# The skip term of an SSD scan: from diagonal matmuls on TensorE to an add on VectorE

### What is the reference?

```python
def ssd_scan(x, dt, a, bm, cm, h0, chunk):
    ...
    l_dec = jnp.exp(jnp.where(causal, seg, -jnp.inf)).astype(x.dtype)
    xdt = x * dt[..., None]
    cb = jnp.einsum('bclgn,bcsgn->bclsg', cm, bm)
    y_diag = jnp.einsum('bclsg,bclsge,bcsgep->bclgep', cb, l_dec, xdt)
    ...
    y_off = jnp.einsum('bclgn,bcgepn,bclge->bclgep', cm, h_in, jnp.exp(a_cum).astype(x.dtype))
    y = (y_diag + y_off).reshape(bsz, seqlen, n_heads, hd)
    return y, h_last.reshape(bsz, n_heads, hd, SSM_STATE)

def mamba_branch(...):
    ...
    y, h_last = ssd_scan(xs, dt, a, bm, cm, h0, chunk)
    y = (y + xs * d_skip[:, None]).reshape(bsz, seqlen, D_B)
    y = rms_norm(y * jax.nn.silu(z), norm_w)
    return y, h_last, new_conv
```

### What was edited?

The diagonal matrices `diagD` and their four matmuls a half go. A bf16 matrix `skipD` with d_skip on the diagonal of each of the 16 heads is built by VectorE at the start of the scan. `m_half` adds it to the product in `Mt`, after a wait for the product. The inner matmuls now each start their own sum. `ye` has one buffer in place of two.

```diff
-            for j in range(8):
-                step(nc.vector.tensor_scalar(out=diagD[:, j, :], in0=identF[:], scalar1=dsk_pp[:, j:j + 1], scalar2=None, op0=ALU.mult))
...
-        ye = [sb("ye%d" % i, (128, 512), F32) for i in range(2)]
+        ye = sb("ye", (128, 512), F32)
+        skipD = sb("skipD", (128, 16, 128), BF16)
...
                 pe.wait_ge(*read_Y[0])
-                for q in range(4):
-                    k = 4 * g + q
-                    nc.tensor.matmul(R2[:, q * 128:(q + 1) * 128], lhsT=diagD[:, k, :], rhs=xbc[f % 2][:, k, tk], start=(q == 0), stop=False,
-                                     skip_group_check=True)
                 pe.wait_ge(M_ready, 2 * t + g + 1)
...
                     ins = nc.tensor.matmul(R2[p0:p0 + 64, (q // 2) * 128:(q // 2 + 1) * 128], lhsT=xtok[f % 2][:, r, hd_ * 64:(hd_ + 1) * 64],
-                                           rhs=Mt[t % 2][:, hd_ * 128:(hd_ + 1) * 128], start=False, stop=(q == 7), skip_group_check=True)
+                                           rhs=Mt[t % 2][:, hd_ * 128:(hd_ + 1) * 128], start=True, stop=True)
...
-                M_ready.inc(nc.vector.scalar_tensor_tensor(out=M3, in0=M3, scalar=3.0e38, in1=CBm[t % 2][:, g:g + 1, :].to_broadcast([128, 8, 128]),
-                                                           op0=ALU.min, op1=ALU.mult))
+                dve.wait_ge(dve_own, dve_own.inc(nc.vector.scalar_tensor_tensor(
+                    out=M3, in0=M3, scalar=3.0e38, in1=CBm[t % 2][:, g:g + 1, :].to_broadcast([128, 8, 128]), op0=ALU.min, op1=ALU.mult)))
+
+                M_ready.inc(nc.vector.tensor_tensor(out=M3, in0=M3, in1=skipD[:, 8 * g:8 * g + 8, :], op=ALU.add))
...
             h_done.inc(nc.vector.memset(hTf[0][:], 0.0))
+            for hd_ in range(16):
+                ins = nc.vector.tensor_scalar(out=skipD[:, hd_, :], in0=identF[:], scalar1=dsk_bc[:, hd_:hd_ + 1], scalar2=None, op0=ALU.mult)
+            dve.wait_ge(dve_own, dve_own.inc(ins))
             cb_mask(0)
```

More of the change, by code:

```diff
@@ L132, in build_nc @@
         onesF = sb("onesF", (128, 128), F32)
-        diagD = sb("diagD", (128, 8, 128), BF16)
         sel = sb("sel", (32, D), BF16)
         RmB = sb("RmB", (64, 16), BF16)
-        cst = sb("cst", (128, 128), F32)
+        cst = sb("cst", (128, 144), F32)
         wdec = sb("wdec", (128, NTILES, 16), F32)
@@ L158, in build_nc @@
         snw_pp = cst[:, 8:16]
-        dsk_pp = cst[:, 16:24]
+        dsk_bc = cst[:, 124:140]
         a_bc = cst[:, 24:40]
@@ L206, in build_nc @@
         cvcs = sb("cvcs", (17, CONV), F32, esP)
-        dskB = sb("dskB", (128, 16), F32, esP)
         RmF = sb("RmF", (64, 16), F32, esP)
@@ L370, in sp_setup @@
                 ld_ws[c].inc(nc.sync.dma_start(out=WS[c], in_=w3[:, :, OV + c * 256:OV + (c + 1) * 256]))
-            for out, in_ in ((bsB, gbs.rearrange("h t -> (h t)")), (dskB, dsk), (cst[:, 24:40], alog), (cst[:, 40:56], dtb)):
+            for out, in_ in ((bsB, gbs.rearrange("h t -> (h t)")), (dsk_bc, dsk), (cst[:, 24:40], alog), (cst[:, 40:56], dtb)):
                 ld_bc.inc(nc.sync.dma_start(out=out[:, :], in_=in_.partition_broadcast(128)))
@@ L540, in dve_setup @@
             step(nc.vector.tensor_copy(out=v3(sel[:], 64), in_=RmF[0:32, :].unsqueeze(2).to_broadcast([32, 16, 64])))
-            dsk3 = dskB[:].rearrange("p (j t) -> p t j", t=2)
-            step(nc.vector.tensor_copy(out=cst[0:64, 16:24], in_=dsk3[0:64, 0, :]))
-            step(nc.vector.tensor_copy(out=cst[64:128, 16:24], in_=dsk3[64:128, 1, :]))
             dve.wait_ge(act_pro, 3)
             step(nc.vector.tensor_scalar(out=a_bc, in0=a_bc, scalar1=-1.0, scalar2=None, op0=ALU.mult))
-            for j in range(8):
-                step(nc.vector.tensor_scalar(out=diagD[:, j, :], in0=identF[:], scalar1=dsk_pp[:, j:j + 1], scalar2=None, op0=ALU.mult))
             dve.wait_ge(ld_ws[0], 32)
@@ L554, in build_nc @@
         DVE_CC = DVE_ROWS + 1 + 8
-        DVE_PRO = DVE_CC + 2 + 2 + 1 + 8
+        DVE_PRO = DVE_CC + 2 + 1
         def freed(m, n):
@@ L1420, in y_half @@
                 dve.wait_ge(E_ready, k + 1)
-                yoe_ready.inc(nc.vector.tensor_tensor(out=ye[g][:], in0=R2[:, 512:1024], in1=Et[t % 2][:, g * 512:(g + 1) * 512], op=ALU.mult))
+                yoe_ready.inc(nc.vector.tensor_tensor(out=ye[:], in0=R2[:, 512:1024], in1=Et[t % 2][:, g * 512:(g + 1) * 512], op=ALU.mult))
                 dve.wait_ge(yoe_ready, k + 1)
                 dve.wait_ge(yd_full, k + 1)
-                ydd_ready.inc(nc.vector.tensor_tensor(out=R2[:, 0:512], in0=R2[:, 0:512], in1=ye[g][:], op=ALU.add))
+                ydd_ready.inc(nc.vector.tensor_tensor(out=R2[:, 0:512], in0=R2[:, 0:512], in1=ye[:], op=ALU.add))
                 dve.wait_ge(ydd_ready, k + 1)
```

### What does the profiler show before the change?

One profiled execution on the slowest core, in us unless ns is written; L12 is line 12 of the kernel. 1 busy time (PEld: TensorE's weight loads), 2 busy tenths in 40 slices (PEclk: granted clock), 3 DMA queues, 4 the chain that ended last, 5 costly groups with the idle time before them and its releaser, 6 DMA issues.

```text
span 1317.9 us, 23728 instructions; the slowest of 8 cores (1297.9 to 1317.9 us)
## 1 busy us (share of the span) xinstructions
PE 1175.5 (89%) x7106; PEld 599.5 (45%) x7106; DVE 937.1 (71%) x1416; ACT 758.2 (58%) x1343; POOL 375.8 (29%) x266
## 2 busy tenths in 40 slices
PE   3597999999999898999679899999999999999776
PEld 3243444444444444444454344544444444455443
DVE  0468687878787787878754567777777777778643
ACT  2374656555555555554533456776777776777532
POOL 2032030302021120203311234444444444444242
PEclk9699999999999999999877688999999999999988
DMA  9999624435253534323266936575567565556132
GB/s 232 208 190 235 175 81 141 120 120 140 93 141 104 159 78 147 83 88 81 79 130 130 232 97 151 130 179 150 156 156 180 140 165 152 146 166 169 65 113 80
DMA packets 247772, 183.98 MB, mean 140 GB/s; under 512 B 121704, under 2 KB 222976, under 8 KB 247520
## 3 DMA queue, kind: packets, MB, share of 16 engines
q1 hardware_dynamic: 232638, 171.83, 46.7%
q0 software_dynamic: 13888, 10.00, 6.2%
q10 hardware_dynamic: 1122, 0.64, 0.2%
HBM read 104.05 MB, written 62.55 MB: 126 GB/s over the span
## 4 chain that ended last, share of the span: by engine, by line
PE 51%; DVE 17%; issue 14%; ACT 8%; SPq 6%; DMA 3%; DVEq 1%; ACTq 0%; POOL 0%; POOLq 0%
PE R L585 20%; PE R L1158 8%; PE MO L1248 7%; DVE acc L833 6%; PE MO L1256 4%; PE R L1179 2%; ACT junkB L1364 2%; SPq L370 2%; PE R L1190 1%; PE R L1265 1%; DMA hd<-hb 1%; DVE XR L1449 1%; DVE sA L808 1%; DMA Wv<-rd 1%; PE R L1209 1%
## 5 line engine op out<-in xcount | busy, mean ns | idle before, releaser
L833 DVE SCALAR_TENSOR_TENSOR acc<-raw,cst,acc 128x512 f32<-128x512 bf16 (+1 forms) x324 | 269.1, 837 | 92.6 <-ACT raw L733 53.0
L910 POOL TENSOR_TENSOR aTr<-mx,ug 128x512 bf16<-128x512 f32 (+1 forms) x72 | 91.3, 1268 | 407.7 <-DVE mx L871 396.1
L585 PE MATMUL R<-xT,Wx 128*128 128x512 bf16 (+1 forms) x864 | 192.6, 372 | 14.9 <-ACT xhat L710 7.0
L1571 POOL TENSOR_TENSOR XR<-XR,nf_bc 128x1024 f32<-128x1024 f32 x34 | 80.0, 2352 | 305.4 <-ACT XR L1368 305.4
L725 ACT ACTIVATE acc<-R,cst 128x512 f32<-128x512 f32 (+1 forms) x108 | 81.1, 751 | 131.5 <-PE R L585 131.1
L1248 PE MATMUL MO<-Wo,aT 128*128 128x512 bf16 x544 | 136.2, 396 | 0.1
L585 PE MATMUL R<-xT,Wg 128*128 128x512 bf16 (+1 forms) x576 | 131.6, 373 | 0.0
L1158 PE MATMUL R<-xT,Wz 128*128 128x512 bf16 (+1 forms) x576 | 131.0, 384 | 0.0
L585 PE MATMUL R<-xT,Wu 128*128 128x512 bf16 (+1 forms) x576 | 130.8, 371 | 0.2 <-ACT xhat L710 0.2
L1256 PE MATMUL MO<-Wo,bT 128*128 128x512 bf16 x544 | 129.6, 394 | 0.0
L585 PEld LDWEIGHTS R<-xT,Wx 128*128 128x128 bf16 x864 | 82.1, 99 | 92.9 <-issue 17.1
(11 more groups left out here) (235 smaller groups left out, 1933.7 us busy)
## 6 DMA issues: line engine op xcount, KB each, us to landing
XF<-xp SPq DMA_DIRECT2D x32, 512.0 KB, 4.7
XR<-xp SPq DMA_DIRECT2D x32, 512.0 KB, 3.7
yp<-XR SPq DMA_DIRECT2D x32, 512.0 KB, 2.8
actd<-actb SPq DMA_DIRECT2D x96, 128.0 KB, 1.8
hd<-hb SPq DMA_DIRECT2D x34, 256.0 KB, 2.3
aT<-atd SPq DMA_DIRECT2D x17, 512.0 KB, 5.0
atd<-aTr SPq DMA_DIRECT2D x64, 128.0 KB, 2.1
Wv<-actd SPq DMA_DIRECT2D x9, 768.0 KB, 6.1
```

Source lines behind the costliest of these rows:

```text
L585: ins = nc.tensor.matmul(ring[k % 6][:, 0:T], lhsT=W[:, kk, c * 128:(c + 1) * 128], rhs=X[:, kk, 0:T], start=(kk == 0), stop=(kk == 7))
L833: ins = nc.vector.scalar_tensor_tensor(out=A, in0=src, scalar=cwb[:, c, k:k + 1], in1=A, op0=ALU.mult, op1=ALU.add)
L910: aT_ready.inc(nc.gpsimd.tensor_tensor(out=aTr[h % 4][:, 0:T], in0=mx[:, h % 2, 0:T], in1=ug[h % 2][:, 0:T], op=ALU.mult))
L1571: fin_ready.inc(nc.gpsimd.tensor_tensor(out=XR[(t - 2) % 3][:], in0=XR[(t - 2) % 3][:], in1=nf_bc[:], op=ALU.mult))
```

### What were the times without the change?

| | |
|---|---|
| median of 3 runs | 1312.54 us |
| profiled execution | 1319.02 us, span of the slowest core 1317.9 us |
| busy over the span | TensorE 1175.5 us (89%), VectorE 937.1 (71%), ScalarE 758.2 (58%), GpSimd 375.8 (29%) |
| 700 to 1000 us (in the scan) | TensorE 287.21 of 300, VectorE 212.07, ScalarE 192.36, GpSimd 114.62 |
| 1000 to 1240 us (in the scan) | TensorE 229.95 of 240, VectorE 187.96, ScalarE 168.00, GpSimd 105.86 |
| L1442, the product into Mt | 68 times, 116.4 us, mean 1712 ns |
| L1202, diagonal matmuls, 650 to 1250 us | 260 recorded, 13.5 + 12.6 us |

### Did it help?

Slower: a run takes 2.1% more time than it did.

The changed kernel takes 1338.61 us (median of 4 runs, 1337.09 to 1341.54) against 1312.54 us before (1307.32 to 1313.03); the ratio is 1.0214, with a 95% interval of 1.0176 to 1.0251. So it is slower, and whether by more than 2% stays open. In some executions the cores of one die show a lower granted clock and the kernel takes some per cent longer; the medians and ratios given here leave these executions out. The profiled execution took 1338.96 us, its slowest core 1337.7 us. Over the span TensorE's busy time fell from 1175.5 to 1140.5 us and VectorE's rose from 937.1 to 1036.4 us. Part of TensorE's fall is not real: the page after counts 6711 matmuls for 6834 weight loads, the page before 7106 for 7106, so some 120 matmul records are missing after.

What follows compares the result with a forecast made beforehand. The prediction took a loop through TensorE, VectorE and ScalarE to bound each tile: 0.86 to 1.39 us added, 0.32 removed, over some 33 tiles 18 to 35 us more. Taking 18 gave 1330 us, range 1310 to 1350.

Steps and rivals of the forecast that it cites:

- The loop: In the scan: TensorE's second half, VectorE from ye to hTf, ScalarE's copy and next Mt; lengthening any part lengthens the tile.
- The rival it named: VectorE and ScalarE have hidden slack, TensorE alone sets the pace, 68 times 0.32 us come off: 1291 us; no separate chance.
- The loop's growth: Per tile in the scan: the second half's add and wait, less its diagonal matmuls, sum to 0.54 to 1.07 us more.
- 0.86 us more for the add with its wait: Second half's add after the Mt product, ahead of hTf: the loop grows by 0.86 to 1.39 us, 0.17 of it wait.
- 0.32 less for four matmuls: The second half's four diagonal matmuls on TensorE leave the loop, 0.32 us; the first half's four lie outside and don't count.
- the low end of its bounds: Second half's add on VectorE: 0.69 to 1.22 us; the skill's doubled bf16 rate would put it at the low end.
- The step that failed: First half's add on VectorE falls into the 2.46 us for which VectorE waits for TensorE, outside the loop.
- the forecast's 0.54: Low end of the predicted growth per tile in the scan, 0.54 to 1.07 us.
- The 18 us of the forecast: Whole scan, some 33 tiles: 18 to 35 us more, of which the low end, 18 us, was taken.
- The build of the skip matrix: Built once while the first z blocks run; with the shorter setup it should cost and give almost nothing.

### Why the prediction held, and where its sum was off

The main cause: the changed kernel adds the skip term on VectorE, and the add for the second half of the heads stands in a loop that sets the period of a tile. TensorE's second half releases VectorE's `ye`; VectorE works without a pause through the product, the add and the residual to the new state `hTf`; ScalarE copies it and only then writes the next tile's `Mt`, for which TensorE waits. With that one add left out the kernel took 1310.11 us in place of 1338.61, about the time before the change (ratio 1.0013, interval 0.9972 to 1.0053). That the two times agree is partly chance: the first half's add, still there, cost about what the removed matmuls gave back, 6 to 9 against 6 to 8 us by the ratios and the times.

- **The forecast was 1330 us, slower, against 1338.61 measured.** The loop was named rightly. The highest chance, 0.69, went to a change within 2%; the measured 1.0214, with an interval from 1.0176 to 1.0251, neither bears that out nor excludes it. The rival it named, that TensorE alone sets the pace and both halves' matmuls come off for 1291 us, fell: with all skip work left out the kernel took 1301.48 us, and a tile went from 15.63 to 15.40 us.
- **A second rival, a full VectorE, which the forecast didn't name, fell for most tiles.** With the first half's add left out, VectorE had 2.21 us of wait again, and the tiles with full z blocks (z projected for 512 tokens) stayed at 16.20 us. It holds for the four tiles with short z blocks, below.
- **The loop's growth was sized well, partly by offset.** Expected were 0.86 us more for the add with its wait and 0.32 less for four matmuls, 0.54 a tile. The tile grew by 0.57, from 15.63 to 16.20. By the runs without the second add and without any skip work, the add costs 0.79 to 0.80 (16.20 less 15.41 or 15.40) and the matmuls gave back 0.23 (15.63 less 15.40). So both terms were put a little too high, by 0.06 and 0.09, and the errors nearly cancelled.
- **The add went at the low end of its bounds.** It was put between 0.69 us, a two-tensor operation on 512 columns, and 1.22 us, the product on 1024. It took 0.69 us for 1024 bf16 columns. The Trainium skill, "VectorE: DVE Perf Modes", section "The perf-mode tier table", lists `tensor_tensor` on bf16 in SBUF at twice its float32 rate; the trace agrees as far as it goes: 0.69 us is also the time of the 512 float32 columns of `ye`, of which one input lies in PSUM.
- **The step that failed: the first half's add "falls into the 2.46 us" of VectorE's wait and costs nothing.** It was priced at 0.69 to 1.22 us, but took 2.20, because GpSimd's multiplication of `hTf` ran beside it; with that multiplication and GpSimd's last one, of the output, cut to 64 of 1024 columns the add took 0.69 and the kernel 1323.00. The trace before had shown this: the product in the same place took 2.20 us (first row below), the other half's 1.22. With full z blocks 2.20 us just filled the wait and cost nothing (15.41 against 15.40 us with and without it, the second half's add being out in both). In the tiles with short z blocks (256 tokens) TensorE's part of the loop is shorter, and VectorE's list became the limit: 16.20 us where the forecast's 0.54 on 14.40 would have given 14.94. With the first half's add left out the kernel took 1329.25 us, so this step is worth 6 to 9 us (by the ratios, 1.0169 against 1.0214, and by the times), most of the 8.6 us by which the forecast fell short.
- **In the short tiles the matmuls gave nothing back.** With no skip work at all these tiles still took 14.40 us. There GpSimd's `xdd` reaches under the second half's product, inside the loop: that product took 1.69 us before and 1.91 us without the skip work, and ended 1.08 us after `xdd` in both (second and third group below).
- **The remainder.** On core 1 of the profiled runs, the first state add (the scan's first `hTf`) came 3.3 us later (738.0 to 741.3), tiles 0 to 27 added 13.6, tiles 27 to 31 8.9, and the rest of the span 6.6: 32.4 us, from 1303.8 to 1336.2. The 18 us of the forecast stood for some 33 tiles alike; the last 15.5 us came from the four steps of tiles 27 to 31, the step to the first sample tile and the end. With GpSimd's two multiplications cut to 64 columns, the short tiles and the step to the first sample tile lost most of that (14.77 and 25.84 us, against 16.20 and 31.36).
- **The build of the skip matrix was put at almost nothing.** On core 4 it took 3.23 us ahead of the first masked C·B product `CBm`, and TensorE's early waits for `CBm` rose from 0.42 and 2.17 us to 3.64 and 4.68. No run took the build away alone; how much of the 3.3 us is its own, and how much the clock of the z blocks at that moment, stays open, all the more as the first state add of one execution differs by up to 9.6 us among the cores.

The first half's product on core 4 before, in a tile with a full z block; then short tiles on core 1, before, with no skip work at all, and after:

```profile
929.50 2.20 DVE L1442 SCALAR_TENSOR_TENSOR Mt<-Mt,CBm 128x1024 bf16<-128x1024 bf16 x1
```

```profile
1184.85 2.48 DVE L1442 SCALAR_TENSOR_TENSOR Mt<-Mt,CBm 128x1024 bf16<-128x1024 bf16 x1
...
1188.06 0.69 DVE L1421 TENSOR_TENSOR ye<-R,Et 128x512 f32<-128x512 f32 x1 [0.73 <-PE R L1219]
...
1189.05 1.90 POOL L1533 TENSOR_TENSOR xdd<-xtok,wdec 128x1024 bf16<-128x1024 bf16 x1
...
1190.34 1.69 DVE L1442 SCALAR_TENSOR_TENSOR Mt<-Mt,CBm 128x1024 bf16<-128x1024 bf16 x1
```

```profile
1178.35 1.89 POOL L1523 TENSOR_TENSOR xdd<-xtok,wdec 128x1024 bf16<-128x1024 bf16 x1
...
1179.41 1.91 DVE L1432 SCALAR_TENSOR_TENSOR Mt<-Mt,CBm 128x1024 bf16<-128x1024 bf16 x1
```

```profile
1203.94 2.50 DVE L1432 SCALAR_TENSOR_TENSOR Mt<-Mt,CBm 128x1024 bf16<-128x1024 bf16 x1
...
1205.32 2.88 POOL L1535 TENSOR_TENSOR hTf<-hTf,cdp 128x1024 f32<-128x1024 f32 x1
...
1206.54 2.20 DVE L1435 TENSOR_TENSOR Mt<-Mt,skipD 128x1024 bf16<-128x1024 bf16 x1
...
1208.67 0.68 DVE L1411 TENSOR_TENSOR ye<-R,Et 128x512 f32<-128x512 f32 x1
```

In the short tile before, VectorE had only 0.73 us to spare ahead of `ye`, and an add of 2.20 us went into it.

### What carries over to other kernels?

Two equal instructions can have very different prices: find the loop that sets the period, and cost a new instruction by whether it stands inside that loop or in a wait beside it. Here one add cost 0.8 us a tile and its twin, in the tiles with full z blocks, nothing. Moving 0.23 us of matmuls out of a loop by putting 0.8 us on another engine of the same loop is a loss, however busy the first engine is: TensorE was busy for 89% of the span and was rid of 272 matmuls, and the kernel became slower. Price an instruction by its neighbours in the same place of the schedule, not by its fastest sample, and check the slack in every kind of tile, the short last ones too.

### What did the runs show of the hardware?

A VectorE operation with two SBUF inputs seems to stand still while GpSimd's operation runs. On core 4 after the change GpSimd's 2.36 us multiplication ended at 945.61, and the product that had begun under it ended 1.08 us later, at 946.69; GpSimd's next ended at 948.45, and the add 0.54 us later, at 948.99. With two of GpSimd's multiplications cut to 64 columns, its `xdd` ended at 944.40 and the product 1.08 us later again, at 945.48. On core 4 after the change this repeats: 31 lengthened products end 1.08 us and 30 lengthened adds 0.55 us after the GpSimd operation. Each time what is left is nearly the operation's own undisturbed time (1.22 and 0.69 us). GpSimd pays as well: its `xdd` took 2.35 us where it began under the add, at 948.41, and 1.90 us without the add. In the same stretch `ye`, with one input in PSUM, kept its 0.68 us beside `xdd`. The Trainium skill, "SBUF — State Buffer", section "Who interferes with whom", says that VectorE and GpSimd share one pair of ports as an exclusive lock; these ends agree with it.

The kernel before was more uneven than the one after: on its core 4, tiles 2 to 5 took about 17.7 us each (granted clock 0.82 from 740 to 840 us), on its core 1 about 15.6 (0.97). The profiled spans lay between 1297.9 and 1317.9 us before and between 1329.4 and 1337.7 after, so the slowest core lost 19.8 us in the profiled runs where core 1 lost 32.4.
